# Order of the recurrence's output products on TensorE: grouped by two heads, the state products in turn in both row halves

### What does this kernel compute?

```python
def step(state, blk):
    qc, kc, vc, gc = blk
    cum = jnp.cumsum(gc, axis=2)
    rel = jnp.where(lower, cum[:, :, :, None, :] - cum[:, :, None, :, :], -jnp.inf)
    scores = jnp.einsum('bhtd,bhsd,bhtsd->bhts', qc, kc, jnp.exp(rel))
    o = (jnp.einsum('bhts,bhsv->bhtv', scores, vc)
         + jnp.einsum('bhtd,bhdv->bhtv', qc * jnp.exp(cum), state))
    cum_end = cum[:, :, -1:, :]
    state = (jnp.exp(cum_end)[:, :, 0, :, None] * state
             + jnp.einsum('bhsd,bhsv->bhdv', kc * jnp.exp(cum_end - cum), vc))
    return state, o
```

### What was edited?

For a unit's outputs both banks are opened first, and both waits for the scores and the one for the state come ahead of all products. The loop over the pair of heads p is now the outer one: two score products (one for each bank), and, where a state enters, two state products, one in rows 0 to 63 and one in rows 64 to 127. Each bank is still reported full with its last product.

```diff
@@ -845,21 +845,25 @@
                     d, t = un[i]
                     b = i % 2
                     if is_full(li, i):
+                        outs = [open_group(("O", li, i, par)) for par in range(2)]
                         for par in range(2):
-                            o = open_group(("O", li, i, par))
-                            r = slice(64 * par, 64 * par + 64)
-                            r = slice(64 * par, 64 * par + 64)
                             pe.wait_ge(*taken_after(("S", li, i, 3, par)))
-                            if i >= 2:
-                                pe.wait_ge(*taken_after(("SU", li, i - 2)))
-                            for p in range(2):
+                        if i >= 2:
+                            pe.wait_ge(*taken_after(("SU", li, i - 2)))
+                        for p in range(2):
+                            for par, o in enumerate(outs):
                                 h = 2 * p + par
                                 last = pe.matmul(o[:, p * 64:(p + 1) * 64], ACC[:, d, par, p, :], IH[:, t, h * 64:(h + 1) * 64],
                                                  start=True, stop=(i < 2))
-                                if i >= 2:
+                                if i < 2 and p:
+                                    last.then_inc(full, 1)
+                            if i >= 2:
+                                for par, o in enumerate(outs):
+                                    r = slice(64 * par, 64 * par + 64)
                                     last = pe.matmul(o[:, p * 64:(p + 1) * 64], XE[b][r, p, 7, :], ST[d][r, p, 64 * par:64 * par + 64],
                                                      start=False, stop=True)
-                            last.then_inc(full, 1)
+                                    if p:
+                                        last.then_inc(full, 1)
                     if i < 6:
                         pe.wait_ge(kd_ready.sem, kd_ready.after((li, i)))
                         o = open_group(("SU", li, i))
```

### Where does the old version spend its time?

One profiled execution on the slowest core, in us unless ns is written; L12 is line 12 of the kernel. 1 busy time (PEld: TensorE's weight loads), 2 busy tenths in 40 slices (PEclk: granted clock), 3 DMA queues, 4 the chain that ended last, 5 costly groups with the idle time before them and its releaser, 6 DMA issues.

```text
span 2126.2 us, 27871 instructions
## 1 busy us (share of the span) xinstructions
PE 1910.1 (90%) x11307; PEld 1587.2 (75%) x11307; DVE 1219.7 (57%) x1792; ACT 915.9 (43%) x1237; POOL 85.2 (4%) x135
## 2 busy tenths in 40 slices
PE   4899878888999999989968889986999889999888
PEld 2677656566777777868845669975999778988777
DVE  3553367746655665445347757766656555544674
ACT  4534523333444443335353345544343446556442
POOL 0100001121000000010000100001000010000000
PEclk9899998979999999999978899998999999999888
DMA  7544200002444442233410045544566454555541
GB/s 259 180 153 144 100 1 1 1 20 97 144 157 159 158 158 80 89 114 119 145 53 1 1 155 192 180 148 159 159 186 191 159 162 161 176 170 167 118 59 40
DMA packets 211453, 261.42 MB, mean 123 GB/s; under 512 B 4657, under 2 KB 173283, under 8 KB 211071
## 3 DMA queue, kind: packets, MB, share of 16 engines
q1 hardware_dynamic: 207690, 248.34, 35.9%
q0 software_dynamic: 3232, 11.15, 2.9%
q10 hardware_dynamic: 405, 0.15, 0.0%
HBM read 258.50 MB, written 1.12 MB: 122 GB/s over the span
## 4 chain that ended last, share of the span: by engine, by line
PE 66%; issue 14%; DVE 9%; ACT 5%; DMA 4%; POOL 1%; SPq 0%; DVEq 0%; ACTq 0%; POOLq 0%
PE acc L634 17%; PE acc L636 16%; PE acc L635 16%; PE acc L664 2%; PE acc L665 2%; DVE scratch L1812 2%; PE acc L808 2%; PE acc L1111 1%; ACT weights_high L1252 1%; DVE weights_low L1644 1%; PE acc L655 1%; DMA weights<-in_w_up_dram 1%; PE acc L1041 1%; PE acc L1087 1%; POOL small L1156 1%
## 5 line engine op out<-in xcount | busy, mean ns | idle before, releaser
L1644 DVE TENSOR_TENSOR weights_low<-weights,weights_high 128x2048 fp32r<-128x2048 f32 x232 | 526.6, 2273 | 586.3 <-ACT weights_high L1252 586.2
L1252 ACT ACTIVATE weights_high<-weights 128x2048 fp32r<-128x2048 f32 x232 | 440.0, 1899 | 608.3 <-DMA weights<-in_w_ada_dram 112.3
L634 PE MATMUL acc<-normed_t_high,weights_high 128*128 128x256 f32 (+1 forms) x1824 | 577.6, 317 | 3.8 <-DVE normed_t_low L1678 2.3
L635 PE MATMUL acc<-normed_t_low,weights_high 128*128 128x256 f32 (+1 forms) x1824 | 564.8, 310 | 0.0
L636 PE MATMUL acc<-normed_t_high,weights_low 128*128 128x256 f32 (+1 forms) x1824 | 563.7, 309 | 0.0
L634 PEld LDWEIGHTS acc<-normed_t_high,weights_high 128*128 128x128 f32 x1824 | 346.4, 190 | 33.3 <-issue 6.3
L635 PEld LDWEIGHTS acc<-normed_t_low,weights_high 128*128 128x128 f32 x1824 | 344.2, 189 | 23.4 <-issue 4.3
L636 PEld LDWEIGHTS acc<-normed_t_high,weights_low 128*128 128x128 f32 x1824 | 344.3, 189 | 20.8
L634 PE MATMUL acc<-weights_high,normed_t_high 128*128 128x512 f32 (+1 forms) x792 | 313.7, 396 | 27.8 <-DVE normed_t_low L1979 27.3
L635 PE MATMUL acc<-weights_low,normed_t_high 128*128 128x512 f32 (+1 forms) x792 | 309.1, 390 | 0.0
L636 PE MATMUL acc<-weights_high,normed_t_low 128*128 128x512 f32 (+1 forms) x792 | 309.1, 390 | 0.0
(11 more groups left out here) (222 smaller groups left out, 2020.2 us busy)
## 6 DMA issues: line engine op xcount, KB each, us to landing
weights<-in_w_ada_dram SPq DMA_DIRECT2D x48, 1024.0 KB, 5.3
weights<-in_w_up_dram SPq DMA_DIRECT2D x44, 1024.0 KB, 5.9
weights<-in_attn_w_in_dram SPq DMA_DIRECT2D x40, 1024.0 KB, 5.1
weights<-in_conv_w_in_dram SPq DMA_DIRECT2D x32, 1024.0 KB, 5.7
weights<-in_w_in_dram SPq DMA_DIRECT2D x24, 1024.0 KB, 6.8
weights<-in_w_down_dram SPq DMA_DIRECT2D x20, 1024.0 KB, 5.1
weights<-in_w_out_dram SPq DMA_DIRECT2D x8, 1024.0 KB, 5.0
weights<-in_conv_w_out_dram SPq DMA_DIRECT2D x8, 1024.0 KB, 5.0
```

The source lines that it names most:

```text
L634: pe.matmul(o, ah, bh, start=start, stop=False)
L635: pe.matmul(o, ah, bl, start=False, stop=False)
L1252: act.activation(hi_slot(n)[:, 0:used], slot(n)[:, 0:used], ACT.Copy).then_inc(hi_in.sem, 1)
L1644: dve.tensor_tensor(slot(n, ring_lo)[:, 0:used], slot(n)[:, 0:used], hi_slot(n)[:, 0:used], ALU.subtract).then_inc(lo_in.sem, 1)
```

### How fast was the old version?

| | us |
|---|---|
| median of 3 runs (lowest to highest) | 2130.18 (2123.47 to 2131.79) |
| the profiled execution, its own time | 2127.97 |
| its span | 2126.2 |
| TensorE matmuls busy | 1910.1 (90%) |
| TensorE weight loads busy | 1587.2 (75%) |
| VectorE busy | 1219.7 (57%) |
| ScalarE busy | 915.9 (43%) |

### What did the forecast say?

Bound by a dependent TensorE-VectorE chain in the two recurrence stretches, not weights. Of 3.6 to 8.2 us saved on products, 3 to 7 us lay on the chain; 4 us kept gave 2126 us, between 2118 and 2132 us.

### Faster or slower?

About level: a run takes 0.4% less time than it did.

The changed kernel takes 2121.38 us (median of 12 runs, 2118.73 to 2124.83), the kernel before 2130.06 us (12 runs, 2123.47 to 2136.54). The ratio is 0.996 with a 95% interval of 0.9947 to 0.9973: 8.5 us less, between 5.8 and 11.3 us.

A forecast was written before the change was run, and what follows sets the result against it.

The forecast's parts named there:

- the products lie on the path: In two recurrence stretches (289-440 and 1170-1205 us), state products stand on the TensorE-VectorE chain: 12.5 of their 14.6 us.
- neighbours in opposite row halves overlap: Two adjacent state products reading opposite row halves take 0.32 to 0.55 us, not 0.73: 0.18 to 0.41 us saved twenty times.
- the pace of the scores: Scores with alternating row halves: 64 records in 5.14 us, 0.16 us for a product with twice the moving columns.
- a product costs 0.36 us whatever stands beside it: In the recurrence units, steps of the chain are 0.36 us apart whatever they multiply.
- the loads set the pace: A state product has two weight loads of 0.186 us each, which were taken to set its 0.36 us.
- the sum: Pair savings of 3.6 to 8.2 us over twenty pairs; the chain's share (12.5 of 14.6) gives 3 to 7 us.
- The 4 us that were kept: Whole-kernel saving kept from the 3 to 7 us on the chain, 0.2% of the time, after expected losses.
- some would be lost to VectorE: In several units VectorE's mask copies (18.2% of the first window) or small attention steps end the wait; no separate size.
- the later closing of the first output delays VectorE: First output closes one product before the second, delaying VectorE's first addition; worst case 8.8 us over twelve units, about 2139 us.

### Why was the prediction right in its range, and where its steps failed?

**What the change gave.** The main cause of the 8.5 us is that TensorE makes the outputs of a recurrence unit in 1.88 us instead of 2.88 us at the full clock, in the ten units where a carried state enters, 10.0 us in all. With the score products made twice, so that a unit takes 2.78 us again under the new order, the kernel took 2127.61 us, 6.2 us more than the changed kernel at the same granted clock (median 0.940 and 0.9395). Its ratio to the kernel before was 0.9993 (0.9975 to 1.0011); that of the change is 0.996 (0.9947 to 0.9973).

**That the products lie on the path: right.** The forecast read from the chain of waits that 12.5 of the 14.6 us of state products, 86%, stood on it. Between the kernel with the score products made twice and the changed one, the products differ by 9.0 us in all and the medians by 6.2 us, about 69%.

**That neighbours in opposite row halves overlap: right, in its size too.** The forecast took 0.18 to 0.41 us for a pair, from the pace of the scores, whose halves alternate. Grouped by two but with neighbours in the same row half, a unit took 2.32 us; with the halves in turn, and in two banks, 1.88 us. That is 0.22 us a pair. The Trainium skill (TensorEngine Tiling (Array Packing), Key Properties) says that different tiles of the array can load weights and multiply in parallel; the traces agree, four loads of two state products take 0.30 us where two took 0.29.

**That a product costs 0.36 us whatever stands beside it, since the loads set the pace: wrong, and this is the step that failed.** The forecast read 0.36 us as the price of two weight loads. It holds 0.22 us for the product and 0.14 us for a change from full rows to half rows or back, which the kernel before makes at every product. With all four score products ahead of the state products, their loads follow at 0.11 us a record, 0.22 us a product. The change took seven such changes in a unit down to three, and each costs 0.14 us: grouping alone, with the same row half twice, took a unit from 2.88 to 2.32 us and the kernel to 2123.78 us (ratio 0.9969, 0.9953 to 0.9985; the whole gain of that kernel can hold some of the clock, below). So more than half of the unit's gain, 0.56 of 1.00 us, came from a term that the sum did not have. The Trainium skill (TensorEngine Tiling (Array Packing), Key Properties) says that a change of the tiling mode drains TensorE. The traces agree in that each change costs time, 0.14 us here; they don't show what happens inside the engine during it.

**The 4 us that were kept: less than half of what was measured.** The sum had 3 to 7 us on the chain and took something off. With both terms, the products' time would have been 10.0 us less. The measured gain was 8.5 us (5.8 to 11.3). The time, 2121.38 us, lay within the forecast range because that reached down to 2118; since the forecast lacked one term for the products and had none for the clock, that it held is in part luck. That some would be lost to VectorE was right. The stretch of the first layer, from its first scores to the merge of the outputs, before and then after (us, then PE, PEld, DVE, ACT, POOL busy, clock):

```profile
core 0: us, PE busy (x) PEld busy (x) DVE busy (x) ACT busy (x) POOL busy (x), PEclk, DMA share, GB/s
279.20:448.70 169.50, 140.73 (x972) 100.39 (x973) 127.84 (x348) 55.77 (x176) 26.11 (x40) 0.87 0.00 1
```

```profile
279.07:443.67 164.60, 131.46 (x973) 92.46 (x973) 127.20 (x348) 55.77 (x176) 25.82 (x40) 0.90 0.00 1
```

TensorE's busy time there fell by 9.3 us and the stretch by 4.9, so its idle time grew from 28.8 to 33.1 us. Part of the 9.3 us is the granted clock, 0.90 in place of 0.87 in these two executions. The added idle time is for the most part longer waits on VectorE. TensorE's longest waits in that stretch, before and after (total us, times, longest; L916 is L920 after, L908 is L912):

```profile
PE acc L916 <- DVE mixer_scratch L1924: 5.9, 3, 2.4
PE acc L908 <- DVEq L1816: 4.9, 4, 1.4
PE acc L803 <- DVEq L1816: 4.6, 5, 1.1
```

```profile
PE acc L920 <- DVE mixer_scratch L1928: 8.4, 4, 3.7
PE acc L912 <- DVEq L1820: 6.2, 5, 1.4
PE acc L803 <- DVEq L1820: 5.2, 5, 1.2
...
PE acc L912 <- DVE scratch L1826: 1.5, 2, 0.9
```

TensorE comes earlier to the attention's products and to their banks, and VectorE, with 127 us of work in the stretch both times, isn't earlier by as much. Where the score products all come first, a unit took 1.59 us and the kernel 2119.72 us (ratio 0.9958, 0.9941 to 0.9976); whether those further 0.29 us a unit reach the end can't be told from these intervals.

**That the later closing of the first output delays VectorE: not seen in the traces.** No addition of the outputs waits in the profile of the changed kernel; in the kernel before, three waited for 1.7 us in all. With the score products made twice, where the first output also closes late, one waited for 1.4 us.

**The granted clock: a second part, which the forecast did not have.** The unchanged kernel ran at a median clock of 0.936 (47 runs), the changed one at 0.9395, and at 0.940 the three other kernels tried, which also open both banks and wait for scores and state ahead of all products. From 279 to 452 us, the profiled executions had 0.85 and 0.86 in the kernel before and 0.88 to 0.89 in the four others. Among 35 runs of the kernel before, 0.001 more clock went with 1.3 us less time, so 0.0035 would go with 4 to 5 us, which is an estimate. At 0.938 to 0.940, nine runs of the kernel before had a median of 2124.94 us, six of the changed kernel 2122.06 us, and six of the one with the score products made twice 2129.15 us. At like clock, then, the change shows about 3 us, not 8.5, and the new order with products as long as before looks about 4 us slower than the old. Put together, as an estimate: 7 us from the shorter products, 4 us lost by the order, 4 to 5 us with the clock. The few runs make these rough, and the clock may itself be an effect of the order.

**What stays open.** Why the clock is higher under the new order, and which of its parts (the waits ahead of all products, or the later closing) costs time at a like clock, no run shows. How much of the 10.0 us is lost for good to VectorE isn't settled either: the interval of the gain holds anything from 5.8 us to the whole, and part of the gain may be the clock. In the profiled pair the second layer's merge begins 8.0 us earlier (1206.8 us, not 1214.8) and the end comes only 3.1 us earlier, though the work between is the same; the granted clock from 1205 to 2126 us was 0.93, not 0.94.

### What carries over to other kernels?

Look at the starts of neighbouring products on TensorE, not at the length of a load or of a product: where products of full and of half rows alternate, each change cost 0.14 us here, more than half of a small product (0.22 us). Group products of one kind first; then put those of half rows in turn in both halves (here into different banks too), so that two take the time of one. Then ask who waits next, since here VectorE took over part of the waits. And compare the granted clock of the runs before a gain is put down to the products alone: here the clock rose with it, and a kernel with the new order and the old length of products was needed to tell them apart.

### What was not expected of the hardware?

A weight load of all 128 rows does overlap a product of all 128 rows that is under way, as the profile models the product's end: eight loads of 0.19 us took 0.97 us, a step of 0.11 us. Where the number of rows changes, the next load comes later, and the change costs 0.14 us. Both prices come from three orders of the same products (2.88, 2.32 and 1.88 us for a unit) and fit two more: 2.76 us by the prices and 2.78 measured with the score products made twice, 1.60 and 1.59 with all score products first.

The mean granted clock was higher in all four kernels that open both banks and wait ahead of the products (0.9395 to 0.940, against 0.936), even where the products of a unit took nearly as long as before (2.78 us, not 2.88).
